# Prompt attention: probabilities multiplied by a diagonal matrix on TensorE instead of scaled on POOL and transposed

## The edit

POOL no longer scales the exponentials in place. For each of a step's two heads and two branches it multiplies the 128 x 128 identity by the rows' factors, which gives a diagonal matrix, kept in a part of `const` that is free by then, doubled by the step's parity. TensorE takes each unscaled block as the stationary operand and the diagonal matrix as the moving one, in an ordinary fp32 matmul in place of the transpose; the result is the block transposed with its columns scaled. POOL waits until the turns of step S - 2 are through before it overwrites their diagonals. The compressed branch keeps its transposes.

```diff
--- before.py
+++ after.py
@@ -414,6 +414,7 @@
         blk = const[:, C_BLK:C_BLK + P]
         hsel = const[:, C_HSEL:C_HSEL + DT * NH].rearrange("p (f h) -> p f h", f=DT)
         reset = const[:, C_RESET:C_RESET + TOK]
+        scales = const[:, C_RESET:C_RESET + 8 * P].rearrange("p (x a n c) -> p x a n c", x=2, a=2, n=2)
 
         def par(q, ft):
             return const[:, C_PAR + q * 8 + ft:C_PAR + q * 8 + ft + 1]
@@ -1441,6 +1442,17 @@
                 mm(pst[:, 4, 0:64], qT[:, i, qt * P:(qt + 1) * P], kbd[:, i // 4, :], start=True, stop=True)\
                     .then_inc(score_mm, 1)
 
+            def turn_scaled(n, *parts):
+
+                if n >= 2:
+                    pe.wait_ge(turn_taken[n % 2], n // 2)
+                x = 0
+                for blocks, scale in parts:
+                    for src in blocks:
+                        last = mm(pst[:, 6 + n % 2, x * P:(x + 1) * P], src, scale, start=True, stop=True)
+                        x += 1
+                last.then_inc(turned, 1)
+
             def turn_group(n, blocks):
 
                 if n >= 2:
@@ -1453,13 +1465,13 @@
                 qt, n = S % 4, turns_to(S)
                 s = sbuf[(2 * S + p) % 6]
                 pe.wait_ge(p_ready, 2 * S + p + 1)
-                slc = [(s[:, x * P:(x + 1) * P], P) for x in range(qt + 1)]
-                win = [(s[:, 512 + x * P:512 + (x + 1) * P], P) for x in range(qt + 1)]
+                slc = [s[:, x * P:(x + 1) * P] for x in range(qt + 1)], scales[:, S % 2, p, 0]
+                win = [s[:, 512 + x * P:512 + (x + 1) * P] for x in range(qt + 1)], scales[:, S % 2, p, 1]
                 if qt < 2:
-                    turn_group(n + p, slc + win)
+                    turn_scaled(n + p, slc, win)
                 else:
-                    turn_group(n + 2 * p, slc)
-                    turn_group(n + 2 * p + 1, win)
+                    turn_scaled(n + 2 * p, slc)
+                    turn_scaled(n + 2 * p + 1, win)
 
             def turn_cmp(S):
                 pe.wait_ge(cmp_ready, S + 1)
@@ -3013,12 +3025,13 @@
             pool.dma_start(kwin_c, I["win_k"].rearrange("b p x t -> p b x t")).then_inc(caches_in, 16)
             for S in range(PAIRS):
                 pool.wait_ge(fac_ready, S + 1)
-                nk, x = P * (S % 4 + 1), S % 3
+                if S >= 2:
+                    pool.wait_ge(turned, turns_to(S - 1))
+                x = S % 3
                 for p in range(2):
-                    s = sbuf[(2 * S + p) % 6]
-                    for n, c in ((1, slice(0, nk)), (2, slice(512, 512 + nk))):
-                        ins = pool.tensor_scalar(s[:, c], s[:, c], stats[:, x, 4, 3 * p + n:3 * p + n + 1], None,
-                                                 ALU.mult)
+                    for n in range(2):
+                        ins = pool.tensor_scalar(scales[:, S % 2, p, n], ident,
+                                                 stats[:, x, 4, 3 * p + n + 1:3 * p + n + 2], None, ALU.mult)
                     ins.then_inc(p_ready, 1)
                 if S < DEC_B * NPG:
                     page = pool.value_load(ptab[0:1, S:S + 1], min_val=0, max_val=I["pages"].shape[0] - 1)
```

## The program it belongs to

```python
p_s = jax.nn.softmax(jnp.where(d_s >= 0, s, NEG_INF), axis=-1)
o_s = jnp.einsum('bkgqs,bkqsd->bkgqd', p_s, vg)
...
p_w = jax.nn.softmax(jnp.where(ok_w, s, NEG_INF), axis=-1)
o_w = jnp.einsum('bkgqs,bskd->bkgqd', p_w, vw)
return gi[..., 0:1] * o_c + gi[..., 1:2] * o_s + gi[..., 2:3] * o_w
```

## The kernel as it stood

| what | before |
|---|---|
| time, median of 3 runs (lowest, highest) | 2783.46 us (2783.2, 2784.24) |
| the profiled execution's own time, its span | 2790.54 us, 2788.9 us |
| busy share of the span: PE, DVE, ACT, POOL | 92%, 62%, 41%, 14% |
| mean granted TensorE clock | 0.962 |
| POOL's scaling (L3020): instructions, first and last start | 128, 2080.0 to 2270.4 us |
| TensorE's turns (L1449): MATMUL records from the exponentials | 348, of which 28 for the samples |

### Its profile

How to read it: one execution, slowest core, us unless ns; L and a number is a source line. 1 busy time by engine, 2 the same in 40 slices (tenths; PEclk the granted TensorE clock), 3 DMA queues, 4 the chain that set the end, 5 groups by cost and what they waited for, 6 DMA issues and landing times.

```text
span 2788.9 us, 59365 instructions
## 1 busy us (share of the span) xinstructions
PE 2556.0 (92%) x24673; PEld 2342.6 (84%) x24673; DVE 1734.1 (62%) x3000; ACT 1139.0 (41%) x2194; POOL 380.4 (14%) x396
## 2 busy tenths in 40 slices
PE   6999987997888889999998979999998898899997
PEld 6999985776777748999996879999975568899997
DVE  6687867076544355787872147878734434777786
ACT  5354532033222204554440254545427753545453
POOL 3000000000232322000004030000018840100000
PEclk9999998998999799999998999999989997999999
DMA  5322320111000012233337412233321011222232
GB/s 192 106 83 92 113 86 1 62 67 53 3 3 3 6 61 82 80 102 101 97 100 185 136 47 91 83 95 110 116 69 43 13 47 42 67 90 89 90 115 72
DMA packets 46072, 215.42 MB, mean 77 GB/s; under 512 B 6256, under 2 KB 6384, under 8 KB 30096
## 3 DMA queue, kind: packets, MB, share of 16 engines
q1 hardware_dynamic: 37152, 174.34, 19.4%
q0 software_dynamic: 8720, 38.28, 4.7%
HBM read 202.49 MB, written 12.17 MB: 77 GB/s over the span
## 4 chain that ended last, share of the span: by engine, by line
PE 52%; DVE 5%; POOL 5%; ACT 3%; issue 3%; DMA 0%; POOLq 0%; DVEq 0%; ACTq 0%; SPq 0%
PE banks L744 22%; PE banks L705 15%; PE banks L879 5%; POOL arena L3020 2%; DVE ring_l L2197 1%; PE banks L1507 1%; PE banks L1449 1%; POOL arena L2938 1%; PE banks L1377 1%; PE banks L1483 1%; ACT arena L2004 1%; PE banks L1433 1%; PE banks L761 1%; PE banks L1349 1%; DVE rr L2254 1%
## 5 line engine op out<-in xcount | busy, mean ns | idle before, releaser
L744 PE MATMUL banks<-xop_h,ring_h 128*128 128x272 f32 x2296 | 663.5, 289 | 20.1 <-ACT banks L1788 8.7
L744 PE MATMUL banks<-xop_l,ring_h 128*128 128x272 f32 x2296 | 661.7, 288 | 0.0
L744 PE MATMUL banks<-xop_h,ring_l 128*128 128x272 f32 x2296 | 660.6, 288 | 0.0
L744 PEld LDWEIGHTS banks<-xop_h,ring_h 128*128 128x128 f32 x2296 | 434.0, 189 | 23.9 <-issue 6.2
L744 PEld LDWEIGHTS banks<-xop_h,ring_l 128*128 128x128 f32 x2296 | 433.8, 189 | 0.0
L744 PEld LDWEIGHTS banks<-xop_l,ring_h 128*128 128x128 f32 x2296 | 433.0, 189 | 0.0
L705 PE MATMUL banks<-hh,wh 128*128 128x272 f32 x1408 | 292.0, 289 | 1.1 <-DVE arena L2378 1.1
L705 PE MATMUL banks<-hl,wh 128*128 128x272 f32 x1408 | 291.1, 288 | 0.0
L705 PE MATMUL banks<-hh,wl 128*128 128x272 f32 x1408 | 289.0, 286 | 0.0
L1629 ACT ACTIVATE ring_h<-arena 128x512 fp32r<-128x512 f32 x328 | 205.8, 627 | 155.1 <-PE banks L744 56.5
L2197 DVE TENSOR_TENSOR ring_l<-arena,ring_h 128x512 fp32r<-128x512 f32 x328 | 224.9, 686 | 4.5 <-ACT ring_h L1629 3.2
(11 more groups left out here) (375 smaller groups left out, 4308.0 us busy)
## 6 DMA issues: line engine op xcount, KB each, us to landing
raw<-in_w_in SPq DMA_DIRECT2D x88, 1024.0 KB, 4.9
raw<-in_w_out SPq DMA_DIRECT2D x96, 384.0 KB, 3.1
raw<-in_w_out SPq DMA_DIRECT2D x32, 256.0 KB, 2.7
raw<-in_w_rk SPq DMA_DIRECT2D x8, 1024.0 KB, 4.9
arena<-in_pages_c POOLq DMA_DIRECT2D x32, 256.0 KB, 7.0
raw<-in_w_kv SPq DMA_DIRECT2D x6, 1024.0 KB, 5.2
raw<-in_w_v SPq DMA_DIRECT2D x4, 1024.0 KB, 4.8
raw<-in_w_o SPq DMA_DIRECT2D x4, 1024.0 KB, 5.0
```

The costliest lines, as they stand in the source:

```text
L744: ins = mm(pst[:, bank, 0:HALF], wt[:, w], x, start=first, stop=last, skip_group_check=True)
```

## Measured

New time over old: 1.0063, so slower.

The changed kernel took 2801.63 us (median of five runs, 2797.86 to 2817.6), against 2784.24 us for the kernel before, also over five (2783.2 to 2789.54). The ratio is 1.0063, with a 95% interval of 1.0043 to 1.0083: slower by some 17 us. The profiled execution took 2801.63 us, its span 2800.0 us, and its mean granted clock was 0.965.

What follows compares the result with a forecast made beforehand. The prediction took TensorE, by work, and POOL, by the waits it hands TensorE, to share the prompt attention's bound. Second records add 35 us, about 18 absorbed: 17 us slower, 2800.5 us, range 2785 to 2813 us.

Steps and rivals of the forecast that it cites:

- The second records: Prompt's attention on TensorE: each of 320 blocks turned by fp32 product costs a second record, 320 x 0.11 = 35 us.
- About 18 us of it would be absorbed: Prompt's attention: TensorE's idle 22 us, nearly all waiting on POOL or ACT's copies, absorbs about 18 of 35 us.
- POOL shared the bound: Prompt's attention: TensorE bounds by work, POOL by waits it hands TensorE; POOL's products shrink to 77 us in all.
- The new wait: POOL's wait on `turned` in the prompt's attention should cost nothing, since exps(S) comes after copies(S-2) on ACT.
- The rival: First half of prompt's attention: POOL with DMA issues sets the clock, waits hide second records; near 2775 us; chance of faster 0.12.

## Looking back

### Why the prediction was right, and where its reason was not

The main cause of the 17 us is the second record that an fp32 product needs where a transpose needs one. With POOL's scaling left as it was and each transpose alone replaced by a product with the identity, the kernel took 2802.06 us, as the changed kernel with 2801.63, and the round of four steps, which repeats eight times, took 26.27 us in both, against 23.79 before; with the diagonals made by POOL and the transposes kept, it took 2787.89 us beside 2788.17 us for the kernel before, with a round of 23.76 us.

*The second records cost 320 x 0.11 = 35 us of TensorE's time.* Right. The busy time of the turns, as the transposes or products of blocks are called here, rose from 45.5 to 82.8 us, by 37.3, and issuing every product of the changed kernel twice cost another 0.10 us for each record.

The Trainium skill's page "Perfetto Trace Analysis", section "Transposes", asks that transposes be done as transposes and not as ordinary matmuls, since they have logic of their own that skips the arithmetic; the trace agrees that the transpose is the cheaper, with 320 records for the transposes and 640 for the products, but does not show that logic. The Trainium skill's page "FP8 and Floating Point Precision", section "TensorE Precision Notes", gives true fp32 as four passes through the array; the trace shows two records to a product, and no run here shows what lies inside one.

*About 18 us of it would be absorbed, leaving 17.* Right in size, in part by luck. TensorE's idle time in the stage fell by 15.9 us, from 24.8 to 8.8, and the stage grew by 16.4 us, from 205.0 to 221.4. At full clock 40 second records of 0.112 us, as in an unbroken row of 63, make 4.5 us a round, of which 2.48 were paid: 2.0 were absorbed, 16 us in eight rounds. Some 3 us more came back at the stage's start, where the first round was only 0.4 us longer than the others instead of 3.6; full clock had returned sooner there, and the prediction had not counted on it. Where the bend lies is seen with products for half of the blocks: up to there a second record cost 0.03 us, in the other half 0.10 us, and beyond that 0.10 us.

*POOL shared the bound, so that its lighter work would give something back.* Wrong, and this is the step that failed: it took a busy POOL for one that TensorE waited on. POOL was busy for 35 to 37 us of 40 in the first half, and its scaling stood at the head of the chain of waits, with 23.2% and 5.5% of 2100 to 2260 us in its two rows. Yet taking its work from 160 to 99 us in the stage left the round of four steps at 23.76 us against 23.79. In 14 of the 16 waits of weight loads put down to POOL, 10.5 of 12.1 us, POOL had been done for 0.2 to 1.0 us, and the load began 0.11 us after one of ACT's copies ended. What the second records filled were waits on ACT: they fell from 22.6 to 7.4 us, those on POOL from 1.1 us to none. The sum came out because the idle time was counted whole, whoever had caused it.

Which property of ACT's makes those waits is not settled. That its copies come late because they queue behind exponentials is argued from one stretch of the timeline and was not isolated; cutting the copies to 60% of their blocks (6 of 10 in four steps) lowered TensorE's waits on them from 22.6 to 13.9 us in the kernel before, but the round only from 23.79 to 23.40 us, as POOL then came last for 3.9 us. Lighter POOL work together with shorter copies under transposes was not tried.

*The new wait, that POOL should not overwrite a diagonal still in use, costs nothing.* Right: in the changed kernel POOL's waits of the stage were on DVE's factors, 110.2 us, and 1.4 us on a DMA; none ended with a turn. With POOL's diagonals, and so with this wait, under transposes the time was that of before.

*The rival, that POOL was the real clock of the first half and the time would fall to 2775 us.* It would have shown as a gain when POOL's work alone was cut, and there was none.

### What to carry to other kernels

Where the busiest engine idles 12% of a stage, work added to it is not paid in full, but neither is it free: here about half of it went into the gaps, and when they were nearly full every further record cost 0.10 of its 0.11 us. An engine at the head of the chain of waits is not yet worth relieving: where the instruction waited for two engines, compare the ends of both with its start, since the view may name the one that was done first, and test by removing that engine's work alone. A wait shorter than the drawn length of a record (0.27 us here) shows as busy time, so the idle time of an engine can understate what it waits. Arithmetic that moves from an engine with time to spare into a transpose is paid on TensorE, at the price of the records that the product adds.

### What the runs showed of the hardware

The stage begins at a lowered TensorE clock, and how long it lasts differed. Windows of 10 us from 2080 on, first before, then after:

```profile
2080.00:2090.00 10.00, 8.12 (x33) 3.35 (x31) 5.99 (x33) 6.60 (x27) 8.50 (x13) 0.67 0.15 47
2090.00:2100.00 10.00, 9.04 (x62) 6.00 (x58) 3.61 (x25) 6.76 (x21) 7.57 (x8) 0.80 0.12 39
```

```profile
2080.00:2090.00 10.00, 9.59 (x81) 6.75 (x77) 4.75 (x28) 8.09 (x28) 6.16 (x11) 1.00 0.17 52
2090.00:2100.00 10.00, 9.57 (x86) 7.87 (x86) 3.87 (x28) 5.80 (x21) 6.88 (x12) 1.00 0.18 52
```

The granted clock was 0.67 and 0.80 in the kernel before and 1.00 in both windows of the changed one: full speed, the upper level of 2.4 GHz, was back by 2096 us with transposes and by 2076 us with products, 22 and 7 us after the stage's first score. The first round of four steps took 3.6 us more than the later ones in the kernel before and 0.4 us more in the changed one, so some 3 us of the products' price came back here. The other traces are split the same way: with transposes alone full speed was back by 2092 and by 2096 us and the first round was 3.6 and 3.3 us longer; with products for half of the blocks, for all, or for all twice it was back by 2080 us and the first round was 1.2 us longer at most. Each is a single execution, and the cause was not isolated.

In the kernel before with shorter copies, a gap on TensorE while POOL loaded the gates (0.88 us busy of 2 from 2186 us) was followed by the lower level of 1.2 GHz: granted clock 0.50 from 2190 to 2196 us, and a round of four steps of 26.59 us where its neighbours took 23.4. The same gap in the kernel before (1.07 us of 2 from 2188 us) was followed by none, and its round was 24.8 us.
